# Moving the output products of a chunked delta rule between its residual and its solution

### What does this kernel compute?

```python
def step(S, inp):
    r_t, k_t, v_t, w_t, kk_t, b_t = inp
    sa = jnp.einsum('bhij,bhj->bhi', S, -kk_t)
    S = (S * w_t[:, :, None, :] + sa[..., None] * b_t[:, :, None, :]
         + v_t[..., None] * k_t[:, :, None, :])
    y = jnp.einsum('bhij,bhj->bhi', S, r_t)
    return S, y
...
S_last, y = lax.scan(step, S0.astype(f32), (tm(r_h), tm(k_h), tm(v_h), tm(w_h), tm(kk), tm(b_h)))
```

### What does the change do?

The stage `my` is split into `m` (the state update) and `y` (the outputs). The output products of chunk `c` now stand in the slot of chunk `c+1`, between its `r` and its `u`; those of the last chunk follow its `m`. `r2` and `u2`, and `r3` and `u3`, which had slots of their own, share one now. `samp_pair` joins the slot of `invert3a`, and `samp_r` that of `invert5a`, behind it; `samp_u` comes behind `invert5b` instead of ahead of it. The stages from `m1` on come up to two slots earlier. A wait of the first outputs on `ss_ready` goes with `y0` and now compares with a value computed in a register.

```diff
-    15: ["samp_pair"],
-    16: ["invert3a"],
+    16: ["samp_pair", "invert3a"],
     18: ["invert3b"],
     21: ["samp_inv_a", "invert4a", "samp_inv_b"],
     22: ["invert4b"],
-    23: ["samp_r"],
-    25: ["invert5a"],
-    26: ["samp_u", "invert5b"],
+    25: ["invert5a", "samp_r"],
+    26: ["invert5b", "samp_u"],
     28: ["samp_out", "r0"],
     30: ["u0"],
-    31: ["my0"],
-    34: ["r1", "u1"],
-    36: ["my1"],
-    37: ["r2"],
-    39: ["u2"],
-    40: ["my2"],
-    41: ["r3"],
-    42: ["u3"],
-    43: ["my3"],
-    44: ["fin"],
-    45: ["mean"],
-    46: ["var"],
+    31: ["m0"],
+    33: ["r1", "y0", "u1"],
+    34: ["m1"],
+    36: ["r2", "y1", "u2"],
+    37: ["m2"],
+    39: ["r3", "y2", "u3"],
+    40: ["m3", "y3"],
+    42: ["fin"],
+    43: ["mean"],
+    44: ["var"],
 }
...
-                elif name[:2] == "my":
-                    c = int(name[2:])
+                elif name[0] == "m" and name[1:].isdigit():
+                    c = int(name[1:])
                     g, rc = c // 2, slice((c % 2) * CHUNK, (c % 2 + 1) * CHUNK)
-                    ycols = slice(SAMP + c * CHUNK, SAMP + (c + 1) * CHUNK)
-                    if c == 0 and not last:
-                        pe.wait_ge(ss_ready, p + 2)
                     count = apart(four + (c + 1 - NCH))
                     pe.wait_ge(u_read, count)
...
                     done.then_inc(m_mm, 1)
+                elif name[0] == "y" and name[1:].isdigit():
+                    c = int(name[1:])
+                    g, rc = c // 2, slice((c % 2) * CHUNK, (c % 2 + 1) * CHUNK)
+                    ycols = slice(SAMP + c * CHUNK, SAMP + (c + 1) * CHUNK)
+                    if c == 0 and not last:
+                        count = apart(one + 1)
+                        pe.wait_ge(ss_ready, count)
                     if c:
                         mm(bank[7][:, ycols], mp[c % 2][:], ar[:, 1, ycols], True, False)
```

### Where does the old version spend its time?

How to read it: one execution, slowest core, us unless ns; L and a number is a source line. 1 busy time by engine, 2 the same in 40 slices (tenths; PEclk the granted TensorE clock), 3 DMA queues, 4 the chain that set the end, 5 groups by cost and what they waited for, 6 DMA issues and landing times.

```text
span 2639.0 us, 58393 instructions
## 1 busy us (share of the span) xinstructions
PE 2560.3 (97%) x23356; PEld 2402.8 (91%) x23356; DVE 1588.5 (60%) x2802; ACT 1122.9 (43%) x1514; POOL 62.8 (2%) x59
## 2 busy tenths in 40 slices
PE   5999999999999999998999999999999999999997
PEld 4988888888888888887899999999999999999996
DVE  5667777776776677775444556655444444445665
ACT  3544555555444445554333333444324324323333
POOL 0000000000000000000000000000000000000000
PEclk8999999999999999999999999999999999999999
DMA  5543334334343434343466765565655655655653
GB/s 158 154 113 93 105 94 108 98 96 109 96 112 96 112 91 108 91 110 82 135 184 185 219 189 159 161 169 163 173 161 159 174 160 160 174 159 161 168 145 97
DMA packets 699658, 361.60 MB, mean 137 GB/s; under 512 B 43905, under 2 KB 698531, under 8 KB 698659
## 3 DMA queue, kind: packets, MB, share of 16 engines
q1 hardware_dynamic: 699598, 360.76, 50.3%
HBM read 346.13 MB, written 14.59 MB: 137 GB/s over the span
## 4 chain that ended last, share of the span: by engine, by line
PE 90%; DVE 5%; DMA 2%; ACT 1%; issue 1%; SPq 0%; DVEq 0%; ACTq 0%
PE bank L615 89%; DVE sd L1678 1%; PE bank L644 1%; DVE yc L1352 1%; DMA raw<-w_in 1%; DVE wl L1690 1%; DVE nrm L1352 0%; DVE bv L1352 0%; DMA gb_scratch<-gat 0%; DVE wl L1346 0%; ACT ysq L1169 0%; DVE sd L1355 0%; DMA ga_scratch<-gat 0%; DMA nsq<-ga_scratch 0%; ACT sd L1172 0%
## 5 line engine op out<-in xcount | busy, mean ns | idle before, releaser
L615 PE MATMUL bank<-xh,wh 128*128 128x288 f32 (+1 forms) x3136 | 1001.5, 319 | 15.9 <-DVE xl L1349 8.8
L615 PE MATMUL bank<-xh,wl 128*128 128x288 f32 (+1 forms) x3136 | 931.0, 297 | 1.4 <-issue 1.4
L615 PE MATMUL bank<-xl,wh 128*128 128x288 f32 (+1 forms) x3136 | 931.4, 297 | 0.0
L615 PEld LDWEIGHTS bank<-xh,wh 128*128 128x128 f32 x3136 | 592.7, 189 | 55.2 <-issue 13.6
L1346 DVE TENSOR_TENSOR wl<-raw,wh 128x2048 fp32r<-128x2048 f32 x206 | 472.0, 2291 | 233.8 <-ACT wh L1040 233.8
L615 PEld LDWEIGHTS bank<-xl,wh 128*128 128x128 f32 x3136 | 594.2, 189 | 6.0
L615 PEld LDWEIGHTS bank<-xh,wl 128*128 128x128 f32 x3136 | 593.5, 189 | 1.6 <-issue 1.6
L615 PE MATMUL bank<-sbh,wl 128*128 128x288 f32 x1792 | 532.1, 297 | 0.0
L615 PE MATMUL bank<-sbh,wh 128*128 128x288 f32 x1792 | 529.4, 295 | 1.6 <-DVE wl L1346 1.6
L615 PE MATMUL bank<-sbl,wh 128*128 128x288 f32 x1792 | 529.9, 296 | 0.0
L1040 ACT ACTIVATE wh<-raw 128x2048 fp32r<-128x2048 f32 x206 | 392.7, 1906 | 285.4 <-PE bank L615 276.2
(11 more groups left out here) (276 smaller groups left out, 2457.6 us busy)
## 6 DMA issues: line engine op xcount, KB each, us to landing
raw<-w_in SPq DMA_DIRECT2D x116, 1024.0 KB, 5.6
raw<-w_up SPq DMA_DIRECT2D x64, 1024.0 KB, 6.3
raw<-w_down SPq DMA_DIRECT2D x64, 1024.0 KB, 5.9
raw<-w_rg_o SPq DMA_DIRECT2D x16, 1024.0 KB, 6.0
raw<-w_rw_o SPq DMA_DIRECT2D x16, 1024.0 KB, 6.0
raw<-w_o SPq DMA_DIRECT2D x16, 1024.0 KB, 5.9
raw<-w_ple_gate SPq DMA_DIRECT2D x16, 1024.0 KB, 6.0
s<-state_rwkv SPq DMA_DIRECT2D x32, 128.0 KB, 4.0
```

What stands on the lines that cost most here:

```text
L615: return pe.matmul(out, lhsT, rhs, start=start, stop=stop, skip_group_check=True)
```

### How fast was the old version?

| what | before |
|---|---|
| median of three runs | 2641.2 us (2640.57 to 2642.54) |
| the profiled execution's own time, its span | 2640.9 us, 2639.0 us |
| granted TensorE clock, mean | 0.99 |
| TensorE matmul busy, share of the span | 2560.3 us, 97% |
| VectorE busy, ScalarE busy | 1588.5 us, 1122.9 us |
| TensorE's share of the chain that ended last | 90% |
| from 172.7 to 1287.9 us, most of the loop: TensorE, VectorE, ScalarE busy | 1093.09, 775.52, 552.75 of 1115.20 us |

### What was predicted before the run?

TensorE was taken to bound the kernel where the change acts; 1.4 us a step from fewer breaks less 0.2 for the wait at m1, about 1.2 us, 20 us in 16 steps, gave 2621 us, range 2609 to 2634 us.

### Did it help?

The kernel now needs 0.89% less time.

With the change the kernel takes 2617.85 us (median of 4 runs, 2616.09 to 2618.78), beside 2640.89 us for the kernel before (median of 4 runs): a ratio of 0.9911, 95% interval 0.9894 to 0.9928, 23 us less. The profiled execution took 2618.61 us with a span of 2616.6 us and a mean granted clock of 0.989.

What follows compares the result with a forecast made beforehand.

Steps and rivals of the forecast that it cites:

- The price of a break: Weight stream of TensorE: four breaks fewer a step, two among the chunks, about 0.35 us each, 1.4 us a step.
- comes out about even: Slots of r and u: outputs fill the copy wait, chunks 2 and 3 now have theirs there too; no net change.
- The samples: Slots of the samples' stages: two breaks fewer a step, at about 0.35 us each, 0.70 us a step.
- The wait at the second update: At m1: VectorE copies us only after the convolution, so m1 would wait some 0.2 to 0.3 us a step.
- The way to slower: VectorE or ScalarE delays TensorE at m1, fin, var by 1.5 us or more a step; about 2650 us, slower 0.06.

### Why was the prediction right, and where it was not?

The forecast was 2621 us, 20 us less; measured were 2617.85 us, 23 us less, within the stated range. The direction was right. That the number came so close is in part luck: 1.2 us a step were forecast where 1.75 were measured, some terms of the sum were mis-sized and one was missing, and part of what the steps gained was lost again behind the loop.

The main cause of the gain is that the output products now run in the time in which TensorE has to wait, between a chunk's residual and its solution, for ScalarE's copy. With the products in the same number of breaks but behind the state update, the kernel took 2640.51 us, all but the 2641.78 us before; between residual and solution it took 2617.85 us. The slot costs TensorE 1.42 us either way, so that the products of chunks 0, 1 and 2 are free there. In the kernel before, behind the update, they cost 0.28, 0.75 and 0.76 us (a slot of 0.85, 1.32 or 1.33 us with them, 0.57 without), 1.79 us a step.

- **The price of a break.** The prediction took 0.35 us for each of four breaks less, the chunks' two among them, and held that the copy that now stands in the slot of chunks 2 and 3 "comes out about even" with the filling. This step failed, in both halves. Putting residual and solution of a chunk into one slot costs 1.42 us against 0.56 + 0.56 us for two breaks, 0.30 us more and not 0.35 less; the filling gives 1.79 us, far more than even. The net of two such merges, 1.79 - 0.59 = 1.20 us, is what the prediction should have had where it had 0.70. The outputs had been priced by how long they run (0.2 and 0.6 us), where it counted what their slot costs with them and without.
- **The samples.** Forecast were 0.70 us a step, the breaks gave 0.55. Alone, the merge was worth only 0.29 us a step and 5.7 us in all, since TensorE then waits 0.24 us for VectorE's low half where the samples' products had stood. With the rest of the change in place it is worth 0.47 us a step, as VectorE is further ahead.
- **The wait at the second update.** Forecast were 0.2 to 0.3 us a step, because VectorE is still in the convolution; measured was a wait of 0.26 us, 3.8 us over 15 steps, and the slot costs 0.32 us more. This term was right.
- **What was missing.** The prediction held TensorE's waits on other engines to be short, and the matmuls' waits are. The weight loads waited as well: 8.0 us over 14 steps for `bv`, the input of the bonus product, at the start of the next step. With `fin`, `mean` and `var` two slots earlier VectorE is ready in time, and that break falls from 1.86 to 1.46 us. With these three stages put back alone it cost 1.86 us again.
- **From the step to the time.** A step became 1.75 us shorter, 26 us in the 15 distances of the loop, and the kernel 23 us faster. Behind the loop part of it is lost again, at two places that the trace shows. One wait for a low half is 3.42 us against 2.00 before; with `fin`, `mean` and `var` alone put back it is 1.84 us, so this is the price of their earlier place. And in the profiled execution the clock fell at a place where it held before (below). What else is lost there is not shown.

The way to slower, more waits of TensorE at the second update, at `fin` and at `var`, did not come about: the wait at the second update was the only one that grew among the three (at `var` the waits for `ysq` add up to 3.7 us, 3.8 before).

### What carries over to other kernels?

When an engine has to wait inside a slot for another engine's answer, look first for work of its own that needs nothing from that answer, and put it there: here 1.79 us of products a step became free, while merging residual and solution without such filling cost the chunks 0.64 us a step. Price a merge from the cost of the whole slot with and without the work, not by the length of the work. And read the waits of the weight loads beside those of the matmuls, and those at the start of the next step: moving stages up also helps what stands behind them.

### What did the runs show of the hardware?

A break is a place where small products interrupt TensorE's stream of weight matmuls. Not every break has a price of its own. The transpose of `fin`, with weights of the full 128 x 128 like those of the stream, goes in without a gap: the stream matmul ahead of it starts at 683.17 us in the kernel after, the transpose at 683.30, the next stream matmul at 683.33, and it costs 0.11 us in all. Eight such transposes of the samples' states cost 0.88 us, again 0.11 each. The two matmuls of `r2`, with 128 x 64, cost 0.56 us. Within the slot of `r2`, `y1` and `u2`, too, each change from 128 x 64 to 128 x 128 to 64 x 64 takes 0.36 us from start to start (673.88, 674.25, 674.61), and two groups of 64 x 64 follow at 0.16 us. In these rows the price goes with the shape of the tiles. The Trainium skill says in "TensorEngine Tiling (Array Packing)", under "Key Properties", that changing the tiling mode drains TensorE, and not just going to another tile; the rows agree, with 0.36 us from start to start where the shape changes and 0.16 where it stays. No run here changed the shape alone, so that the rest of the difference between these products (their columns and their number) is not parted from it.

In the profiled execution of the kernel after, TensorE stood for 1.8 us at 1346 us and had been streaming again for over a microsecond when its clock fell to half. The end of the wait, and busy times by stretch, after (the columns are PE, PEld, DVE, ACT and POOL busy, then PEclk, which is the granted clock, DMA share, GB/s):

```profile
1347.97 0.39 PE L611 MATMUL bank<-sbh,wh 128*128 128x288 f32 x1 [1.84 <-DVE wl L1346]
```

```profile
1348.00:1349.00 1.00, 1.00 (x7) 1.00 (x8) 0.81 (x3) 0.41 (x2) 0.00 (x0) 1.00 0.01 5
1349.00:1350.00 1.00, 1.00 (x8) 1.00 (x7) 1.00 (x1) 0.00 (x0) 0.00 (x0) 0.68 0.69 161
1350.00:1351.00 1.00, 1.00 (x6) 1.00 (x5) 1.00 (x2) 0.00 (x0) 0.00 (x0) 0.50 1.01 257
1351.00:1352.00 1.00, 1.00 (x6) 1.00 (x5) 0.43 (x2) 0.00 (x0) 0.00 (x0) 0.50 1.13 339
1352.00:1353.00 1.00, 1.00 (x7) 1.00 (x6) 0.00 (x0) 0.00 (x0) 0.00 (x0) 0.61 1.18 299
1353.00:1354.00 1.00, 1.00 (x10) 1.00 (x9) 0.00 (x0) 0.00 (x0) 0.00 (x0) 1.00 1.18 325
```

The shares missing to 1.00 add up to 0.32 + 0.50 + 0.50 + 0.39 = 1.7 us of full clock lost. 0.50 is the lower of the two levels, 1.2 against 2.4 GHz. The kernel before waited 1.6 us at the same place and kept 1.00; the kernel with `fin`, `mean` and `var` put back by two slots waited 1.9 us there and kept 1.00 as well. What decides it can't be told from these traces.
